# Late modulation of a two-layer mixer: features on the partitions, one multiply-and-sum per transfer on VectorE

### What is the reference?

```python
def reference(x, c, norm_w, ada_w, ada_b, ...):
    cond = jax.nn.silu(c)                                  # 2048
    for layer in range(2):
        mod = cond @ ada_w[layer] + ada_b[layer]           # 2048 x 6144
        shift, scale, gate = jnp.split(mod[:, None, :], 3, axis=-1)
        h = rms_norm(x, norm_w[layer]) * (1.0 + scale) + shift
        y = even_mixer(h, ...) if layer == 0 else odd_mixer(h, ...)
        x = x + gate * y
    return rms_norm(x, final_norm_w)
```

### What does the change do?

`ada_late` is transposed on its way into the kernel's inputs: a piece (one transfer) now has 128 features on the partitions and 1024 inputs along the columns. The row `c` comes in on all partitions (1 MB), ScalarE takes its tanh and VectorE makes silu of it, times two, once. Then one VectorE operation per piece multiplies it by half the row, sums along the columns, and adds the bias (first half) or the sum so far (second half). Accumulator, products with ones, stages and their waits go. The 128 pieces are spread over slots 6 to 311 of the 320 slots of heads 0 to 4.

```diff
+        N_LATE, LATE_FROM, LATE_SLOTS = 128, 6, 5 * 8 * SLOTS - 14
+        late_slot = [LATE_FROM + p * LATE_SLOTS // N_LATE for p in range(N_LATE)]
...
+        c_row, c_tanh = res[:, 4 * T:8 * T], res[:, 0:4 * T]
...
             def ada_pair(n):
-                wait(sp, ada_used, 2 * n - 2)
+                wait(sp, ada_used, n - 1)
                 sp.dma_start(ada_t[:, n % 2 * 2 * ADA_W:(n % 2 + 1) * 2 * ADA_W], ada_late[n]).then_inc(in_ada[n % 2], 16)
+            sp.wait_ge(hn_ok, KC)
+            sp.dma_start(c_row, t["c_row"]).then_inc(in_row, 16)
+            for n in range(2):
+                ada_pair(n)
...
-                    ada_pair(8 * h + c)
+                    for n in range(2, N_LATE):
+                        if (h, c) in AT0 and block_slot(AT0[h, c] - 1) <= late_slot[n - 2] < block_slot(AT0[h, c]):
+                            ada_pair(n)
...
-            def ada_stage(b, out):
-                pe.wait_ge(ada_used, 16 * (b + 1))
-                wait(pe, ada_out, b)
-                for j in range(4):
-                    for q in range(4):
-                        ins = mm(out[Q[q], j:j + 1], ada_acc[:, j * P + 32 * q:j * P + 32 * q + 32], ones[:, 0:1], start=True, stop=True,
-                                 tile_position=(0, 32 * q))
-                ins.then_inc(ada_sum, 1)
...
+            act.wait_ge(in_row, 16)
+            f(c_tanh, c_row, ACT.Tanh, scale=0.5).then_inc(tanh_c, 1)
...
-            def ada_tile(kk):
-                w, c = ada_t[:, kk % 4 * ADA_W:(kk % 4 + 1) * ADA_W], silu_c[:, kk:kk + 1]
-                if kk == 0:
-                    ins = V.tensor_scalar(ada_acc[:], w, c, None, ALU.mult)
-                else:
-                    ins = V.scalar_tensor_tensor(out=ada_acc[:], in0=w, scalar=c, in1=ada_acc[:], op0=ALU.mult, op1=ALU.add)
-                ins.then_inc(ada_used, 1)
...
+            def ada_piece(p):
+                w, at = ada_t[:, p % 2 * 1024:p % 2 * 1024 + 1024], ADA_AT[p // 8] + p // 2 % 4
+                dve.wait_ge(in_ada[p % 2], IN_BASE + 16 * (p // 2 + 1))
+                wait(dve, ada_used, p)
+                V.tensor_tensor_reduce(out=w, in0=w, in1=c_row[:, p % 2 * 1024:p % 2 * 1024 + 1024], scale=0.5,
+                                       scalar=(mod if p % 2 else ada_b)[:, at:at + 1], op0=ALU.mult, op1=ALU.add,
+                                       accum_out=mod[:, at:at + 1]).then_inc(ada_used, 1)
...
-                    if s % 4 == 0:
-                        ada_next(h, s // 4)
+                    if h == 0 and s == 4:
+                        dve.wait_ge(tanh_c, 2)
+                        step(V.scalar_tensor_tensor(out=c_row, in0=c_tanh, scalar=1.0, in1=c_row, op0=ALU.add, op1=ALU.mult))
+                    for p in range(N_LATE):
+                        if late_slot[p] == h * NC0 * SLOTS + s:
+                            ada_piece(p)
```

More of the change, by code:

```diff
@@ L279, in build @@
         ada_used = sem("ada_used")
-        ada_sum = sem("ada_sum")
-        ada_out = sem("ada_out")
+        in_row = sem("in_row")
         in_w = [sem(f"in_w{i}") for i in range(2)]
@@ L414, in build, with block_slot @@
         ADA_AT = [32 + 4 * b for b in (0, 1, 2, 3, 8, 9, 10, 11, 4, 5, 6, 7, 12, 13, 14, 15)]
-        B_OUT0, B_L1 = NH0, NH0 + 4
+        N_LATE, LATE_FROM, LATE_SLOTS = 128, 6, 5 * 8 * SLOTS - 14
+        late_slot = [LATE_FROM + p * LATE_SLOTS // N_LATE for p in range(N_LATE)]
+        def block_slot(n):
+            if n < 0:
+                return -1
+            h, c = STREAM0[n]
+            return h * NC0 * SLOTS + (SLOTS * c if h >= N_EARLY or c < 3 else 24 + 10 * (c - 4))
+        c_row, c_tanh = res[:, 4 * T:8 * T], res[:, 0:4 * T]
         OUT_D, OUT_P = [(5, 7), (7, 9), (9, 11), (11, 13), (13, 16)], [(0, 1), (1, 2), (2, 3), (3, 4), (4, 5)]
@@ L471, in build @@
         LAST_W = (0, 3, 5, 7)
-        LAST_ADA = 10
         DA_S_AT = (0, P, 0, 0)
@@ L487, in build @@
         SPLIT1 = [range(4, 6), range(6, 8), range(8, 10), range(10, 12), range(12, 14), range(14, 15), range(15, 16)]
-        L1_ADA = (2, 4, 5, 6)
         def merged(own, before):
@@ L603, in out_loads @@
                         load_w(i, 2, n0 + c + 2)
-                    if not base and n > 0:
-                        ada_pair(8 * B_OUT0 + 2 * n)
-                        ada_pair(8 * B_OUT0 + 2 * n + 1)
             def out_stores(i):
@@ L615, in _ @@
             load_w(0, 2, N_OUT0 + 1)
-            for n in range(2):
-                ada_pair(8 * B_OUT0 + n)
             load_w(0, 2, N_OUT0 + 2)
@@ L648, in group_loads @@
                     load_w(g, 8, N_L1 + c)
-                    ada_pair(8 * (B_L1 + g) + c - 1)
             group_loads(0)
@@ L987, in values @@
                 pe.wait_ge(ATev_ok, h * 4 + 4)
-                pe.wait_ge(ada_out, h + 1)
+                wait(pe, dy_ok, h)
                 for b in range(TT):
@@ L993, in values @@
                 ins.then_inc(pv_ok, 1)
-            def ada_stage(b, out):
-                pe.wait_ge(ada_used, 16 * (b + 1))
-                wait(pe, ada_out, b)
-                for j in range(4):
-                    for q in range(4):
-                        ins = mm(out[Q[q], j:j + 1], ada_acc[:, j * P + 32 * q:j * P + 32 * q + 32], ones[:, 0:1], start=True, stop=True,
-                                 tile_position=(0, 32 * q))
-                ins.then_inc(ada_sum, 1)
-            def head_ada(h):
-                if h == 0:
-                    pe.wait_ge(gates_ok, 2)
-                else:
-                    pe.wait_ge(dy_ok, h)
-                ada_stage(h, OA)
             def scan_stages(h, st, first):
@@ L1028, in tail_stages @@
                     st.setdefault((LAST_T if last else DA_T)[b], []).append(lambda b=b: turn(h, b))
-                if not last:
-                    st[0].append(lambda: head_ada(h))
                 st.setdefault(LAST_VALUES if last else SLOT_VALUES, []).append(lambda: values(h))
@@ L1039, in head_stages @@
                       60: [lambda: av_tokens(h)]}
-                if h == NH0 - 1:
-                    st[62] = [lambda: head_ada(h)]
                 scan_stages(h, st, 0)
@@ L1059, in head @@
                 if h == NH0 - 1:
-                    st[8 * SLOTS + LAST_S[0]].append(lambda: scores(h, 0))
+                    st.setdefault(8 * SLOTS + LAST_S[0], []).append(lambda: scores(h, 0))
                 for s in range(NC0 * SLOTS):
@@ L1087, in row_sums @@
                 mm(TR, ones, (sqa0, sqa1)[stage][:], start=True, stop=False)
-                if stage == 0:
-                    ada_stage(B_OUT0 + 3, OA)
                 pe.wait_ge(osq_ok, KC * (stage + 1))
@@ L1100, in out_chunks @@
                             proj_slot(n0 + c, 2, i, s, (res_ok, i * 2 + (base + c - 1)))
-                            if s == 1 and c == 0 and i % 2 == 0:
-                                ada_stage(B_OUT0 + i // 2 - 1, OA)
                 if last:
@@ L1169, in turn1 @@
                 wait(pe, ev1_ok, g * GH + u - 1)
-                if u == 7:
-                    pe.wait_ge(ada_out, B_L1 + g + 1)
                 if u % 2 == 0:
@@ L1197, in values1 @@
                 ins.then_inc(pv1_ok, 1)
-            def ada1(g):
-                pe.wait_ge(t1_ok, 16 * g + 16)
-                ada_stage(B_L1 + g, OA)
             def group_stages(g):
@@ L1211, in group_stages @@
                     st.setdefault(16 * w + 9, []).append(lambda w=w: scores1(g, w))
-                st[L1_T[g][3][0]].append(lambda: ada1(g))
                 return st
@@ L2147, in tail_stages @@
                     st.setdefault((LAST_S if last else DA_B)[b], []).append(lambda b=b: biased(h, b))
-                if not last:
-                    st[0].append(lambda: ada_finish(h, OA))
                 for b in range(TT):
@@ L2200, in head @@
                     split_y(3)
-                    ada_finish(h, OA)
                 z_silu(h, 7)
@@ L2210, in _ @@
             tail = tail_stages(NH0 - 1)
-            def ada_four(n):
-                for kk in range(n % 4 * 4, n % 4 * 4 + 4):
-                    ada_next(B_OUT0 + n // 4, kk)
             for s in range(max(tail) + 1):
@@ L2218, in _ @@
                     g()
-                if s == LAST_ADA:
-                    ada_four(0)
                 if s in LAST_LO:
@@ L2246, in out_chunks @@
                     n = 2 * i + c
[L2247 to L2251, removed]
                     dve.wait_ge(proj, i * 2 + (n0 + c + 1))
@@ L2263, in _ @@
             out_chunks(7, N_OUT0, 0, xr, 0, 32, osq)
+            dve.wait_ge(ada_used, N_LATE)
             V.scalar_tensor_tensor(out=modA[:, KC:2 * KC], in0=mod[:, 64:80], scalar=1.0,
@@ L2270, in _ @@
             split_lo(N_KV + 1, 0, 0, 0)
-            ada_finish(B_OUT0 + 3, OA)
             for q in (1, 2):
@@ L2275, in _ @@
             dve.wait_ge(modA_ok, len(PIECES) + 1)
-            dve.wait_ge(ada_out, B_OUT0 + 4)
             for k in range(KC + 1):
@@ L2373, in group_stages @@
```

(8 more changed lines are left out.)

### What did one profiled run look like?

How to read it: one execution, slowest core, us unless ns; L and a number is a source line. 1 busy time by engine, 2 the same in 40 slices (tenths; PEclk the granted TensorE clock), 3 DMA queues, 4 the chain that set the end, 5 groups by cost and what they waited for, 6 DMA issues and landing times.

```text
span 1792.0 us, 29072 instructions
## 1 busy us (share of the span) xinstructions
PE 1757.9 (98%) x11736; PEld 1408.6 (79%) x11736; DVE 1206.8 (67%) x2412; ACT 679.4 (38%) x1505; POOL 7.2 (0%) x14
## 2 busy tenths in 40 slices
PE   7899999999999999999999999999999999999997
PEld 3668787888878787888877888788888888888887
DVE  3876677675858686765857766747777777783333
ACT  4335344343435353443535322423332333253221
POOL 0000000000000000000000000000000000000001
PEclk9999999999999999999999999999999999999999
DMA  9983323333333433233232877343333333324332
GB/s 375 384 331 138 128 106 124 118 137 117 120 110 118 146 108 125 106 112 141 107 119 102 277 241 242 116 147 142 112 121 134 130 118 112 142 83 153 118 119 105
DMA packets 56085, 268.08 MB, mean 150 GB/s; under 512 B 6280, under 2 KB 7944, under 8 KB 35728
## 3 DMA queue, kind: packets, MB, share of 16 engines
q1 hardware_dynamic: 55952, 266.23, 41.7%
HBM read 257.28 MB, written 8.93 MB: 149 GB/s over the span
## 4 chain that ended last, share of the span: by engine, by line
PE 94%; DMA 3%; DVE 2%; SPq 0%; ACT 0%; issue 0%; DVEq 0%; ACTq 0%
PE psum L700 26%; PE psum L702 25%; PE psum L701 25%; DMA ada_x<-in_ada_first 2%; PE psum L739 1%; PE psum L1162 1%; PE psum L740 1%; PE psum L973 1%; PE psum L741 1%; PE psum L992 1%; PE psum L1189 1%; PE psum L717 1%; PE psum L1175 1%; PE psum L851 1%; PE psum L872 1%; PE psum L983 0%
## 5 line engine op out<-in xcount | busy, mean ns | idle before, releaser
L700 PE MATMUL psum<-mov_hi,w_hi 128*128 128x512 f32 x1952 | 789.6, 404 | 0.9 <-DVE w_lo L1724 0.6
L702 PE MATMUL psum<-mov_hi,w_lo 128*128 128x512 f32 x1952 | 763.0, 391 | 0.0
L701 PE MATMUL psum<-mov_lo,w_hi 128*128 128x512 f32 x1952 | 761.8, 390 | 0.0
L700 PEld LDWEIGHTS psum<-mov_hi,w_hi 128*128 128x128 f32 x1952 | 367.1, 188 | 85.7 <-issue 11.6
L702 PEld LDWEIGHTS psum<-mov_hi,w_lo 128*128 128x128 f32 x1952 | 366.9, 188 | 79.4
L701 PEld LDWEIGHTS psum<-mov_lo,w_hi 128*128 128x128 f32 x1952 | 367.8, 188 | 67.2
L1724 DVE TENSOR_TENSOR w_lo<-w_raw,w_hi 128x512 fp32r<-128x512 f32 x504 | 336.0, 684 | 101.0 <-ACT w_hi L1306 100.4
L1306 ACT ACTIVATE w_hi<-w_raw 128x512 fp32r<-128x512 f32 x504 | 291.1, 621 | 11.5 <-PE psum L702 10.9
L1740 DVE SCALAR_TENSOR_TENSOR ada_acc<-ada_t,silu_c,ada_acc 128x512 f32<-128x512 f32 x240 | 178.6, 744 | 10.4 <-DMA ada_t<-in_ada_late 3.2
L1643 ACT ACTIVATE pr<-pr,st 128x128 f32<-128x128 f32 x128 | 49.7, 390 | 119.5 <-DVE st L2336 119.5
L1597 ACT ACTIVATE osq<-res 128x512 f32<-128x512 f32 x28 | 17.7, 633 | 203.2 <-DVE res L2254 203.1
(11 more groups left out here) (379 smaller groups left out, 1822.4 us busy)
## 6 DMA issues: line engine op xcount, KB each, us to landing
w_raw<-in_w_pack SPq DMA_DIRECT2D x126, 1024.0 KB, 4.8
ada_t<-in_ada_late SPq DMA_DIRECT2D x128, 512.0 KB, 5.6
x_in<-in_ada_first SPq DMA_DIRECT2D x14, 1024.0 KB, 8.6
w_raw<-in_w_early SPq DMA_DIRECT2D x8, 896.0 KB, 9.4
ada_t<-in_ada_first SPq DMA_DIRECT2D x7, 1024.0 KB, 7.3
ada_x<-in_ada_first SPq DMA_DIRECT2D x7, 1024.0 KB, 12.1
res<-in_x_t SPq DMA_DIRECT2D x4, 1024.0 KB, 8.3
xr<-in_x_t SPq DMA_DIRECT2D x16, 256.0 KB, 3.7
```

The costliest lines, as they stand in the source:

```text
L700: mm(PJ[r], w_hi[r][:, ks], mov_hi[:, kt], start=(j == 0), stop=False)
L701: mm(PJ[r], w_hi[r][:, ks], mov_lo[:, kt], start=False, stop=False)
L702: ins = mm(PJ[r], w_lo[r][:, ks], mov_hi[:, kt], start=False, stop=(j == KC - 1))
```

### How long did it take before?

| what | value |
|---|---|
| median of three runs | 1794.38 us (1793.57 to 1797.4) |
| profiled execution, its own time | 1793.83 us |
| its span | 1792.0 us |
| TensorE busy | 1757.9 us (98%) |
| VectorE busy | 1206.8 us (67%) |
| ScalarE busy | 679.4 us (38%) |
| share of TensorE in the chain that ended last | 94% |
| `ada_t<-in_ada_late`, 128 transfers of 512 KB | 5.6 us to landing (median) |
| late-modulation stages of heads 0 and 1 on TensorE | start at 232.3 and 330.4 us |

### Did it help?

Slower: a run takes 2.2% more time than it did.

The change makes the kernel slower: 1833.36 us median (1832.05 to 1837.37) against 1794.24 us (1793.57 to 1797.4), a ratio of 1.0225 with a 95% interval of 1.0213 to 1.0237. The forecast was 1800 us. The profiled execution took 1837.37 us, the longest of the four; its span is 1835.6 us, 43.6 us over that of before.

The account below looks back on a forecast made before the run. TensorE was taken to set the end, with VectorE mattering only when it delivers late. Added waits and row work of +17 us less 8 us for removed stages made +9, shaded to +6: 1800 us, 8 in 10 between 1785 and 1816.

Parts of the forecast that it names:

- The removed TensorE stages: Sixteen late-modulation stages leave TensorE, eight at 0.4 us and eight standing alone at 0.6 us, giving back about 8 us.
- The new operation's length: On VectorE, 256 to 512 columns adds 0.33 us, so a 1024-column operation should take 1.2 to 1.4 us.
- VectorE's load: Heads 0 to 4: 25.6 operations per head, some 31 us against 12; TensorE waits 4 us in each of heads 1 to 4.
- TensorE turns softmax block 2: After a head's start: 0.6 us of slack against 3 us more VectorE work, so TensorE waits 2 to 2.5 us.
- loading and preparing the row: Head 0: the row's load, its tanh and its product add 1 to 2 us.
- The sum: Whole kernel: +17 - 8 = +9 us, shaded to +6 because idle time later in the head absorbs some.
- The rival: VectorE's lateness is all absorbed in its waits for TensorE; only the stages' removal counts, 1786 us; faster was given 0.32.

### Why was the prediction wrong?

1800 us was forecast, 1785 to 1816 the range; it took 1833.4 us, against 1794.2 before.

**The removed TensorE stages: right.** Sixteen stages of small products were put at 8 us, half of them at 0.4 and half at 0.6 us each. With only the first transfer made and half the columns, TensorE did not wait, and the kernel was 8.4 us faster than before; in the traces eight stages in the heads are worth some 0.4 us each and the eight behind them 0.6.

**The new operation's length: right.** 1.2 to 1.4 us were read for 1024 columns from a 256-column and a 512-column operation of before; it is 1.28 us.

**VectorE's load: right in size, in part by luck, and wrongly shaded.** 25.6 operations in a head where VectorE is already busy nine tenths of the time were expected to make TensorE wait, about half of it where TensorE turns softmax block 2, in all for 16 us, with 1 to 2 us more for loading and preparing the row. (The added work up to that turn was put at 3 us; four operations of 1.3 us for two of 0.74 make 3.7. The stretch called the first 30 us of a head was shown for 20.) With the long operations but only one transfer the kernel took 1807.0 us; with short ones and one transfer 1786.6 us. The difference, 20.4 us, is the load alone. But at the softmax turns TensorE waits 1.2 to 1.9 us in each of heads 1 to 4, 6.0 us in all, where 2 to 2.5 us a head were forecast; more than half of its 15.0 us of stops is about a microsecond each at the key, norm and inverse products behind them, and the row cost nothing that shows. The sum was then shaded from +9 to +6 us, since idle time later in a head would absorb some. It does not: one transfer alone leaves the kernel at +12.6 us.

**The step that failed: the sum had no term for the transfers.** It took each piece to be there when VectorE came to it. Before, a head had 8 transfers of 512 KB; now it has 25.6, one every 3.8 us, with the same two buffers, each issued only when its buffer is free. That leaves some 6.3 us from issue to use (an estimate: twice 3.8, less the operation's 1.3). The page of before gave 5.6 us from issue to landing as a median, and the queue carries 1 MB of weights for every block besides; this was in view and was not put against the time that two buffers leave. After the change the median landed in 3.8 us, but once in a head a piece went out just behind the next head's gate row (256 KB) and 1 MB of weights and took 6.4 to 9.7 us. VectorE stood 32.2 us before pieces that had not landed (3.2 us before the change). It works in order, so the transposes that TensorE needs stood behind, and TensorE stopped once in each of the five heads for 1.9 to 4.6 us in front of a product of the delta rule's inverse, 16.0 us in all. The missing term measures 26.4 us, from 1833.4 down to 1807.0 when only the first transfer is made. In the forecast's terms: -8 and +17 were added up; measured are -8.4, +20.4 and +26.4, which makes +38.4 where the medians differ by 39.1.

**Within that term: TensorE's clock.** With the longest of these stops the granted clock fell to its lower level, and projection products came every 0.42 us instead of 0.23 for some microseconds. That cost about 15 us in heads 0 to 4. With one transfer, or with half the columns, it cost 1.7 us.

**The main cause, outright.** The 49 us that heads 0 to 4 lost are late transfers and long operations on a VectorE without slack, and each makes the other dear. Against the kernel with neither (1786.6 us), late transfers alone cost 12.2 us (half the columns: 1798.9), long operations alone 20.4 us (one transfer: 1807.0), and both together 46.7 us (1833.4): 14 us more than the sum of the two. In the traces the clock loses 1.7 us with either alone and 15.4 with both, 12 us more than the two together. A third buffer in heads 0 to 2, nothing left out, gave back 20 us (1813.0), and so did moving the gate row's load to two blocks later (1813.8), which also lets the weights behind it go out earlier before the piece; after either the clock loses about 3.4 us, so more than half of what they gave back is clock.

**The rival did not come about.** It was that VectorE's lateness is absorbed in its own waits and the time ends at 1786 us. That time was measured only with transfers and half of each operation taken away.

The third buffer and the moved load together were not tried, nor were fewer pieces in the stretch at a head's start where VectorE is full.

### What carries over to other kernels?

When work is squeezed into fewer stages, check its supply as well as its engine: time between two uses, times the buffers, less the use itself, against the longest time from issue to landing with everything that the queue carries ahead. Here two buffers left some 6.3 us and three some 10, against 6.4 to 9.7 us for the pieces behind the gate row; with three, VectorE's waits for transfers until 480 us were 0.9 and 0.7 us. On an in-order engine that is busy for 86 to 91 us of 105, as VectorE in heads 1 to 4, a late transfer is not an idle wait but a delay for all that stands behind it; late transfers cost 12 us where VectorE had slack (it waited 37.0 us for them) and 26 us where it had none (32.2 us). Where the waits fall counts more than their sum: 26.4 us of them cost 20 us less than 32.2 us had.

### What did the runs show of the hardware?

In the changed kernel the granted clock fell during or right after each of TensorE's stops of 2.24, 2.60, 3.25, 4.09 and 4.61 us, and what it costs until it is back is dear beside such a stop. TensorE in five-microsecond stretches behind the stop of 3.25 us, which ended at 205.35 us (busy, granted clock, DMA share, GB/s):

```profile
205.00:210.00 5.00, 4.65 (x41) 0.50 0.70 238
210.00:215.00 5.00, 5.00 (x51) 0.87 0.74 283
```

0.50 is the lower of its two levels, 1.2 GHz of 2.4. These stretches lose 3.2 us to the clock, about as much as the stop itself.

After the changed kernel's stops of 1.7 to 1.9 us (372.95, 533.88 and 549.72 us) the stretches show 1.00, but the length of a stop does not settle it. Its stop of 1.89 us at a softmax turn, until 372.95 us, left the clock up (first two rows); with only one transfer the same stop, just as long, until 358.07 us, was followed by a fall (last two rows). That fall is the 1.7 us that this run lost to the clock.

```profile
370.00:375.00 5.00, 3.11 (x16) 1.00 0.58 183
375.00:380.00 5.00, 5.00 (x23) 1.00 0.02 5
...
355.00:360.00 5.00, 3.11 (x15) 0.88 0.00 0
360.00:365.00 5.00, 5.00 (x18) 0.78 0.02 5
```
